# Running sums of eight heads as two rounded products, and low parts of the front panels moved to GpSimd

## The edit

The softplus sp is split as the weights are: `sphi` is sp rounded, on ScalarE, `splo = sp - sphi`, on VectorE and in the place of sp. The ten fp32 products become twenty of rounded operands (`F32R`), each weight block with `sphi` and with `splo`; `tri` and `negones` hold only 0 and -1 and need no low part. The split is made in two parts, the 768 columns of key blocks 1 to 3 first, then the 512 of block 0. TensorE makes 18 instead of 12 matmuls of panel 2hd+1 ahead of the running sums, and 6 instead of 12 behind them. The 28 low parts of a layer's front panels go from VectorE to GpSimd. The constants `tri` and `negones` are made on the chip and no longer loaded.

```diff
@@ GpSimd
                 for s in range(4):
                     cut(s, L, L * 0)
+                with pool.Fori(1, FRONT // 4) as i:
+                    for s in range(4):
+                        low(s, L, i)
                 for s in range(3):
                     cut(s, L, FRONT // 4)
@@ ScalarE, head loop
                     A(soft[:, :], soft[:, :], ACT.Ln, bias=1.0).then_inc(ln_ready, 1)
+                    for k, part in enumerate(SP_PARTS):
+                        act.wait_ge(sp_ready, 2 * n - 1 + k)
+                        A(sphi[:, part], sp[:, part], ACT.Copy).then_inc(sphi_ready, 1)
                     next_panel(2 * hd)
@@ VectorE
                 norm(L, 0, lambda c: h[:, c, :], T, "mix_g", xlo, xhi)
-                for n in range(4, 16):
-                    front_low(n)
...
                     dve.wait_ge(ln_ready, L * SB_HEADS + hd + 1)
-                    STT(out=sp[:, :], in0=zps[:, 0:ZCOLS], scalar=0.0, in1=soft[:, :], op0=ALU.max, op1=ALU.add).then_inc(sp_ready, 1)
-                    front_low(12 + 2 * hd + 4)
+                    for part in SP_PARTS:
+                        STT(out=sp[:, part], in0=zps[:, part], scalar=0.0, in1=soft[:, part], op0=ALU.max, op1=ALU.add).then_inc(sp_ready, 1)
+                    for k, part in enumerate(SP_PARTS):
+                        dve.wait_ge(sphi_ready, (L * SB_HEADS + hd) * 2 + (k + 1))
+                        TT(splo[:, part], sp[:, part], sphi[:, part].bitcast(F32), ALU.subtract).then_inc(splo_ready, 1)
...
                     if hd < 4:
                         cv(hd)
-                    front_low(12 + 2 * hd + 5)
@@ TensorE
                     front(2 * hd)
-                    front(2 * hd + 1, range(0, 4))
+                    front(2 * hd + 1, range(0, 6))
-                    pe.wait_ge(sp_ready, L * SB_HEADS + hd + 1)
                     for sb in range(TB - 1, -1, -1):
+                        pe.wait_ge(splo_ready, (L * SB_HEADS + hd) * 2 + (1 if sb else 2))
                         z = zps[:, ZO[sb]:ZO[sb] + ZW[sb]]
                         for sj in range(sb + 1, TB):
-                            MM(z[:, ZW[sb] - ZW[sj]:], cst("negones"), sp[:, ZO[sj]:ZO[sj] + ZW[sj]], start=False, stop=False, skip_group_check=True)
-                        ins = MM(z, cst("tri"), sp[:, ZO[sb]:ZO[sb] + ZW[sb]], start=False, stop=True, skip_group_check=True)
+                            for x in (sphi, splo):
+                                MM(z[:, ZW[sb] - ZW[sj]:], negones[:, :], x[:, ZO[sj]:ZO[sj] + ZW[sj]], start=False, stop=False, skip_group_check=True)
+                        for x in (sphi, splo):
+                            ins = MM(z, tri[:, :], x[:, ZO[sb]:ZO[sb] + ZW[sb]], start=False, stop=x is splo, skip_group_check=True)
                     ins.then_inc(c_done, 1)
-                    front(2 * hd + 1, range(4, KC))
+                    front(2 * hd + 1, range(6, KC))
```

More of the change, by code:

```diff
@@ L97 @@
 ZCOLS = sum(ZW)
-CONSTS = ("ident", "ones", "negones", "tri", "iota", "negmask", "steps")
+SP_PARTS = (slice(ZO[1], ZCOLS), slice(0, ZO[1]))
+CONSTS = ("ident", "ones", "iota", "negmask", "steps")
 SEGS = ((0, 1, 16), (1, 2, 8), (3, 4, 4), (7, 8, 2), (15, 1, 1))
@@ L153, in build_trunk @@
         sp = place("sp", E + 4 * T * 4, [ZCOLS], F32)
+        splo = place("splo", E + 4 * T * 4, [ZCOLS], F32R)
         soft = place("soft", E + 16 * T * 4, [ZCOLS], F32)
@@ L201, in build_trunk @@
         el = place("el", E + 2 * 2 * DT * 4, [2, 2, DT], F32R)
-        const = place("const", region(6 * 512 + 128), [6 * P + 2 * TOPK], F32)
+        const = place("const", region(4 * 512 + 128), [4 * P + 2 * TOPK], F32)
         fifteen = place("fifteen", region(32), [1], U32)
@@ L207, in build_trunk @@
         par = place("par", region(PAR_COLS * 4), [PAR_COLS], F32)
-        std = place("std", region(T * 4), [T], F32)
+        STD = region(T * 4)
+        std = place("std", STD, [T], F32)
         SQ = region(4 * T * 4)
+        assert SQ == STD + T * 4
+        sphi = place("sphi", STD, [ZCOLS], F32R)
         sq = place("sq", SQ, [2, T], F32)
@@ L227, in build_trunk @@
         small = place("small", region(64 * 4), [64], F32)
+        negones = place("negones", region(P * 4), [P], F32R)
+        tri = place("tri", region(P * 4), [P], F32R)
         assert top[0] <= nc.sbuf_usable_end, (top[0], nc.sbuf_usable_end)
@@ L277, in build_trunk @@
         qkv_copied, vt_done, vt_copied = sem("qkv_copied"), sem("vt_done"), sem("vt_copied")
-        z_done, ln_ready, sp_ready, c_done, a_ready, y_done = (
-            sem(n) for n in ("z_done", "ln_ready", "sp_ready", "c_done", "a_ready", "y_done"))
+        z_done, ln_ready, sp_ready, sphi_ready, splo_ready, c_done, a_ready, y_done = (
+            sem(n) for n in ("z_done", "ln_ready", "sp_ready", "sphi_ready", "splo_ready", "c_done", "a_ready", "y_done"))
         yhi_ready, ylo_ready = sem("yhi_ready"), sem("ylo_ready")
@@ L821, in low @@
                 TT(wlo[:, a:a + 1024], raw[:, a:a + 1024], whi[:, a:a + 1024].bitcast(F32), ALU.subtract).then_inc(split[s], 1)
[L823 to L828, removed]
             def hold(s_, n):
@@ L859, in _ @@
             dve.wait_ge(const_loaded, 16)
+            TS(negones[:, :], cst("ones"), -1.0, None, ALU.mult)
+            TS(tri[:, :], cst("negmask"), 0.0, -1.0, ALU.is_lt, ALU.mult)
             V.tensor_copy(identb[:, :], cst("ident")).then_inc(consts_ready, 1)
@@ L1624 @@
     const = np.concatenate([
-        np.eye(P, dtype=np.float32), np.ones((P, P), np.float32), -np.ones((P, P), np.float32),
-        -low, np.tile(i, (P, 1)), low * np.float32(-1e30),
+        np.eye(P, dtype=np.float32), np.ones((P, P), np.float32), np.tile(i, (P, 1)), low * np.float32(-1e30),
         np.tile(np.float32(ROW_START), (P, 1)), np.tile(i[:TOPK], (P, 1))], axis=1)
```

## The program it belongs to

```python
z = jnp.einsum("bhqd,bhkd->bhqk", qb, kb).astype(jnp.float32) * scale
log_beta = jax.nn.log_sigmoid(z)
log_keep = jnp.where(mask, log_beta - z, 0.0)            # = -softplus(z)
after = lax.cumsum(log_keep, axis=3, reverse=True) - log_keep
a = jnp.where(mask, jnp.exp(log_beta + after), 0.0)
outs.append(jnp.einsum("bhqk,bhkd->bhqd", a.astype(vb.dtype), vb))
```

## Where the time went without the edit

| | us |
|---|---|
| median of three runs | 4077.72 |
| the profiled execution, its own time | 4082.92 |
| its span on the core | 4081.1 |
| TensorE busy, share of the span | 3968.8, 97% |
| TensorE weight loads | 3397.6, 83% |
| VectorE | 2779.3, 68% |
| ScalarE | 1747.4, 43% |
| GpSimd | 1187.2, 29% |
| chain that ended last | TensorE 69%, VectorE 13%, DMA 7% |

### Its profile

The page is one execution under the profiler, slowest core; times in us unless marked ns, Lnnn a source line. Parts: engine busy times, 40 slices in busy tenths (PEclk is TensorE's granted clock), DMA queues, the critical chain, the costliest instruction groups (busy, mean ns, idle before and its releaser), DMA issues.

```text
span 4081.1 us, 59579 instructions
## 1 busy us (share of the span) xinstructions
PE 3968.8 (97%) x19810; PEld 3397.6 (83%) x19810; DVE 2779.3 (68%) x4527; ACT 1747.4 (43%) x3160; POOL 1187.2 (29%) x802
## 2 busy tenths in 40 slices
PE   8999999999999999999999999999999999999998
PEld 6677887789999998888776778877899999888876
DVE  2684341688797967787737833418887979677776
ACT  3633123235666644343345321323366666433333
POOL 1014572431122422222200155643211224222221
PEclk9999999999999999999999999999999999999999
DMA  3112331246887999999721132312477889999995
GB/s 129 47 62 85 106 109 62 98 147 234 301 290 282 407 333 350 343 356 337 260 67 52 57 103 100 117 58 92 160 266 275 320 297 413 325 338 342 341 340 186
DMA packets 358738, 876.36 MB, mean 215 GB/s; under 512 B 27664, under 2 KB 189712, under 8 KB 351632
## 3 DMA queue, kind: packets, MB, share of 16 engines
q1 hardware_dynamic: 152208, 506.63, 34.4%
q0 software_dynamic: 73728, 268.47, 17.7%
q10 hardware_dynamic: 132608, 99.10, 8.1%
HBM read 772.90 MB, written 101.19 MB: 214 GB/s over the span
## 4 chain that ended last, share of the span: by engine, by line
PE 69%; DVE 13%; DMA 7%; issue 3%; DVEq 3%; ACTq 2%; ACT 2%; POOL 1%; SPq 0%; POOLq 0%
PE ps L1243 40%; PE ps L1565 18%; DMA act_e<-early_gelu 3%; DMA raw<-in_experts 3%; PE ps L1543 3%; DVE wlo L821 2%; ACTq L513 1%; DVE ubuf L1097 1%; DVE acc L1104 1%; PE ps L1264 1%; PE ps L1311 1%; PE ps L1256 1%; PE ps L1329 1%; PE ps L1322 1%; PE ps L1321 1%
## 5 line engine op out<-in xcount | busy, mean ns | idle before, releaser
L1243 PE MATMUL ps<-xhi,whi 128*128 128x384 f32 (+1 forms) x3264 | 1188.9, 364 | 46.3 <-DVE wlo L821 26.6
L1243 PE MATMUL ps<-xlo,whi 128*128 128x384 f32 (+1 forms) x3264 | 1163.3, 356 | 0.0
L1243 PE MATMUL ps<-xhi,wlo 128*128 128x384 f32 (+1 forms) x3264 | 1162.7, 356 | 0.0
L482 ACT ACTIVATE whi<-raw 128x1024 fp32r<-128x1024 f32 x666 | 698.5, 1054 | 358.8 <-PE ps L1565 267.2
L821 DVE TENSOR_TENSOR wlo<-raw,whi 128x1024 fp32r<-128x1024 f32 x496 | 603.6, 1219 | 167.4 <-ACT whi L482 157.6
L1243 PEld LDWEIGHTS ps<-xhi,whi 128*128 128x128 f32 x3264 | 617.1, 189 | 106.1 <-issue 41.4
L1243 PEld LDWEIGHTS ps<-xlo,whi 128*128 128x128 f32 x3264 | 617.3, 189 | 50.5 <-issue 5.3
L1243 PEld LDWEIGHTS ps<-xhi,wlo 128*128 128x128 f32 x3264 | 616.7, 189 | 48.6
L1565 PE MATMUL ps<-whi,eh 128*128 128x512 f32 x1536 | 600.0, 391 | 12.8 <-DVE el L1204 10.7
L1565 PE MATMUL ps<-wlo,eh 128*128 128x512 f32 x1536 | 599.1, 390 | 0.0
L1565 PE MATMUL ps<-whi,el 128*128 128x512 f32 x1536 | 599.1, 390 | 0.0
(11 more groups left out here) (220 smaller groups left out, 4903.9 us busy)
## 6 DMA issues: line engine op xcount, KB each, us to landing
raw<-in_experts SPq DMA_DIRECT2D x512, 512.0 KB
raw<-in_back SPq DMA_DIRECT2D x112, 512.0 KB
gate_table<-gbuf SPq DMA_DIRECT2D x48, 1024.0 KB
act_e<-early_gelu ACTq DMA_DIRECT2D x124, 384.0 KB
gtile<-gate_table ACTq DMA_DIRECT2D x30, 1536.0 KB
raw<-in_front SPq DMA_DIRECT2D x64, 512.0 KB
raw<-in_gates SPq DMA_DIRECT2D x48, 512.0 KB
early_gelu<-weighted SPq DMA_DIRECT2D x124, 192.0 KB
```

The lines of the kernel that those rows point to most:

```text
L482: A(whi[:, SLOT[s]:SLOT[s] + 1024], raw[:, SLOT[s]:SLOT[s] + 1024], ACT.Copy).then_inc(rounded[s], 1)
L1243: ins = MM(out, w[:, a:a + P], x[:, c, t0:], start=(i == 0 and n == 0), stop=(i == len(chunks) - 1 and n == 2))
```

## On the chip

Run time stayed within half a per cent, up by 0.5%.

| | before | after |
|---|---|---|
| median of five runs each, us | 4077.6 | 4097.03 |
| lowest to highest, us | 4075.25 to 4081.71 | 4089.4 to 4102.47 |
| the profiled execution, its own time, us | 4082.92 | 4094.91 |
| mean granted TensorE clock in it | 0.994 | 0.987 |

The ratio is 1.005, with a 95% interval of 1.0039 to 1.0062: the change makes the kernel slower by 19.4 us, where +16 us had been worked out.

The account below looks back on a forecast made before the run. VectorE was taken to bound the heads from head 1 on; its third `yt`, 6.2 and 7.8 us later in the two layers, gave +14 us, with one clock loss +16 us: 4094 us, range 4071 to 4108 us.

Parts of the forecast that it names:

- TensorE's part: Running sums in each head: 2.7 us in place of 4.44, a head 1.6 us shorter, a period of 19.7 us.
- Rival (4): Running sums: rounded 128-column products no cheaper than fp32, sums of 3.6 us, +2.5 us; chance counted within the forecast's 0.61.
- The collision: Head loop: each low part on GpSimd meets VectorE's taps and costs VectorE 1.98 us, two a head.
- VectorE's heads: VectorE's work per head, heads 1 to 6, after the change: 21.1, 20.2, 21.1, 19.7, 23.6, 24.2 us.
- about 0.35 us less in heads 1, 3 and 7: VectorE's net +3.5 us a head is 0.35 us smaller where the one-input first tap runs beside GpSimd.
- VectorE as the bound from head 1 on: Head loop: TensorE's period of 19.7 us is below or at VectorE's work in each head, so VectorE sets the pace.
- The third `yt`: VectorE's result after head 7 that releases panel 18 on TensorE: 6.2 us later in the first layer, 7.8 in the second.
- The clock behind the wait: TensorE idles some 8 us before panel 18 in each layer; a lower clock then loses 1.7 us, counted once.
- The second rival: Head loop: one low part of two collides, or a loss is 1 us; 4073 to 4078 us, no change; chance 0.15.
- The first: Rival: collisions cost nothing on the path; VectorE's heads 14.5 to 20 us, -10 us a layer, 4058 us; chance 0.12.
- the third: Rival: whole low parts lost, more cuts collide, clock falls in heads where TensorE waits 4 us; 4107 us; chance 0.12.

Follow-up runs that it names:

- the kernel in which GpSimd only writes: The changed kernel with GpSimd's 28 low parts of a layer left out and three memsets of the same tile in place of each: 4058.27 us.
- the changed kernel with the taps early: The changed kernel with VectorE's taps spread anew over the heads, 10 of them in head 0 in place of none: 4077.72 us.

## Review

### Why the prediction was right, and where its terms were off

- **TensorE's part.** Sums of 2.9 us against 2.7, a head of 19.81 us (108.71 to 128.52) against 19.7. Right. Rival (4) is out: at two places the spacing is even 0.06 us (132.42 to 132.48), the lower bound.
- **The collision.** 1.98 us, as read from one instruction in the earlier trace rows. Right, and it decides the case: in head 1, two of them less 2.45 us saved and 2.0 us for the split give +3.5 us; the block grew from 18.0 to 21.55 us.
- **VectorE's heads.** Measured from start to start less idle time, for heads 1 to 6: 21.55, 20.38, 21.55, 19.73, 24.0 and 24.17 us, against 21.1, 20.2, 21.1, 19.7, 23.6 and 24.2. The term that failed is "about 0.35 us less in heads 1, 3 and 7, where the first tap has one input": the one-input tap is stopped as well (2.53 us for L891). Nor does all of the `sc` in head 5 escape: its one-input instruction L904 took 1.93 us in place of 0.49. Head 7 up to the third `yt` took 30.4 us against 29.9; the two gate panels' cuts cost it 5.5 us, as worked out (15 taps of 17.65 us in place of 14.30, and L913 with 2.82 us in place of 0.68).
- **VectorE as the bound from head 1 on.** Right, but at the end of head 2 it still waited 0.92 us, which the sum left out. TensorE had waited 1.66 us for `splo` in that head, and its granted clock was 0.83 over 150 to 160 us; what each did was not tested.
- **The third `yt`.** +9.2 us in the first layer against +6.2; the terms above make up the difference: 0.45 in heads 1 and 3 each, 0.2 and 0.9 of waiting in head 2, 0.4 in head 5, 0.5 in head 7. In the second layer +13.0 against +7.8: from head 1's softplus to the third `yt` it grew by 11.4 us in place of 9.4, and ahead of that softplus some 3 us went to a lower clock that the prediction had not placed there.
- **The clock behind the wait.** 1.7 us had been counted once. From the third `yt` to the mean it took 24.74 and 24.42 us in place of 21.95: 2.8 and 2.5 us, in both layers.

At the two means the front stages are thus 27.4 us longer together, more than the 19.4 us between the medians and the 12.0 us between the two profiled executions. The difference lies in two stretches behind the front stages, which vary from kernel to kernel. From the first layer's mean to the second layer's z it is 1815.7 us before, 1808.5 after, and 1805.9 to 1820.4 in the experiments; from the second layer's mean to the end 1757.6 before, 1749.2 after, and 1742.5 to 1754.4 in the experiments. The 7.2 and 8.4 us less in these two account for the profiled pair. Whether the change has a part in them, and why the medians lie 8 us under the sum of the stages, stays open. The forecast's closeness owes something to this: its terms for the stages were too small by some 11 us.

The second rival (half of the collisions) falls with the taps of heads 1 and 2, where both low parts hit. The first did not come, since the collisions lie on the path; the kernel in which GpSimd only writes shows its figure, 4058.27 us. Its "14.5 to 20 us" for VectorE's heads does not follow from its terms: 2.0 less 2.45 us on 16.2 to 21.1 us gives 15.7 to 20.6, and in that kernel heads 5 and 6 took 20.64 and 20.24 us. Of the third one part came, a lower clock within the heads, in both layers; its collisions of the whole low part did not. In the first layer of the changed kernel two stretches read (columns as in the earlier trace rows):

```profile
150.00:160.00 10.00, 8.34 (x35) 6.38 (x34) 9.21 (x11) 6.00 (x6) 2.37 (x1) 0.83 0.14 52
...
240.00:250.00 10.00, 10.00 (x35) 7.31 (x35) 9.29 (x10) 4.54 (x5) 4.23 (x2) 0.69 0.18 54
```

TensorE had waited 1.66 and 2.48 us for `splo` there, less than the 4 us or more that the rival had named.

### What to carry to other kernels

Work moved to GpSimd to relieve VectorE has to be priced by what it stops: here a subtraction of 2.4 us saved VectorE 1.22 us and took 1.98 us. A shortened step on the bounding engine makes another engine's hidden losses visible, so read the reserve of the second engine head by head, not as an average; and if its work can be moved to a head where it idles, do both together (here nothing for the one and 6.8 us for the other alone, 22 us for the pair).

### What the runs showed of the hardware that was not expected

- A VectorE instruction with one SBUF tensor as input was slowed beside GpSimd: 2.53 us beside a subtraction in place of 0.55, and 1.12 us beside a memset, which only writes. The Trainium skill (SBUF — State Buffer, Who interferes with whom) names `tensor_scalar` among the instructions that can take the ports shared with GpSimd; the two rows agree, though no row shows which ports an instruction took.
- In head 1 rounded products of 128 columns were followed by the next after 0.11 to 0.16 us, and at two places after 0.06 us (132.42 to 132.48), both times from `negones` with `sphi` to `negones` with `splo`; the same step took 0.11 us at 131.68.
- The granted clock also fell where TensorE had waited no more than in the kernel before. In the second layer of the changed kernel two stretches around head 0 read:

```profile
2120.00:2130.00 10.00, 8.31 (x35) 5.01 (x34) 0.00 (x0) 4.51 (x7) 2.34 (x1) 0.84 0.31 105
2130.00:2140.00 10.00, 10.00 (x37) 8.02 (x37) 3.12 (x4) 8.83 (x9) 1.13 (x1) 0.82 0.00 1
```

The means of 0.84 and 0.82 mix the two levels, 2.4 and 1.2 GHz. In the kernel before, with the same 3.31 us of busy TensorE in the 5 us ahead of the first z, the clock stayed at 1.00, and so it did in the changed kernel with the taps early. What sets it off here is open.
